# Eight projection tiles, the score copies and the diagonals change place in the order of a sparse-attention stage

## The edit

It takes eight tiles out of the scoring of blocks 3 to 7 (1, 1, 1, 2 and 3 tiles) and adds them to the last group, which grows from 15 to 23. It puts the copy of a finished chunk to S behind the second relu of the next chunk, where it stood behind the first. It makes the diagonal matrix of block i+1 at the ninth step of block i's scoring, where it stood after that scoring's last step; the diagonals of blocks 0 and 1 stay at the head of the list.

```diff
-    FILL = (2, 4, 2, 3, 4, 5, 6, 7, 15)
+    FILL = (2, 4, 2, 2, 3, 4, 4, 4, 23)
...
         for n, (c, p) in enumerate(self.idx_steps(i)):
             ticks.append(("idx", i, n))
-            if p == 0 and c > 0:
+            if p == 1 and c > 0:
                 ticks.append(("S", i, c - 1))
+            if n == 8 and i < NB - 1:
+                ticks.append(("diag", i + 1, 0))
             if n == 0 and i >= 3:
                 ticks.append(("fin", i - 3, 1))
...
-        return ticks + [("S", i, i)] + done + ([("diag", i + 1, 0)] if 1 <= i < NB - 1 else [])
+        return ticks + [("S", i, i)] + done
```

## The computation

```python
h = rms_norm(x, norm_gain); proj = h @ w_in          # split into columns
# A: gMLP  (a_u, a_v, a_z)      y_a = (gelu(a_u) * spatial(a_v) * silu(a_z)) @ w_branch_a
# M: attention into 256 memory tokens
# B: sparse attention, per block of 128 queries:
rel   = relu(einsum('bthd,bsd->bths', iqb, ik) * IDX_DIM ** -0.5)   # 16 indexer heads of 64
score = einsum('bth,bths->bts', iwb, rel)                           # weighted sum over the heads
score = where(causal, score, -inf)
_, sel = top_k(score, 256)                                          # keys kept per query
p = softmax(where(valid, q @ k_sel * B_HEAD_DIM ** -0.5, -inf))     # 8 heads, 2 KV heads
y_b = ((p @ v_sel) * silu(b_z)) @ w_branch_b
merged = sigmoid(g_a) * y_a + sigmoid(g_b) * y_b + sigmoid(g_m) * y_m
x = x + merged @ w_out
```

## Where the time went without the edit

| | |
|---|---|
| time, median of 3 runs | 2056.18 us |
| profiled execution: own time, span of its slowest core | 2057.2 us, 2055.6 us |
| TensorE busy | 1831.4 us (89%) |
| VectorE busy | 956.3 us (47%) |
| ScalarE busy | 918.5 us (45%) |
| GpSimd busy | 413.9 us (20%) |
| mean granted TensorE clock of the eight cores | 0.964 to 0.969 |

### Its profile

The page is one execution under the profiler, slowest core; times in us unless marked ns, Lnnn a source line. Parts: engine busy times, 40 slices in busy tenths (PEclk is TensorE's granted clock), DMA queues, the critical chain, the costliest instruction groups (busy, mean ns, idle before and its releaser), DMA issues.

```text
span 2055.6 us, 29675 instructions; the slowest of 8 cores (2049.1 to 2055.6 us)
## 1 busy us (share of the span) xinstructions
PE 1831.4 (89%) x9472; PEld 845.1 (41%) x9472; DVE 956.3 (47%) x1439; ACT 918.5 (45%) x1504; POOL 413.9 (20%) x525
## 2 busy tenths in 40 slices
PE   0999997877888989899985887998999999999999
PEld 0777543222232323324432443444444444444444
DVE  3788322588888789595894011227311111111111
ACT  2788335576777787786623522843111111111000
POOL 0254545120110101000130100135131221212200
PEclk9999999988999999999997998999999999999999
DMA  9457971431121202031033399360866447646692
GB/s 215 149 202 212 152 116 59 55 49 24 28 32 21 32 1 22 6 31 17 1 42 45 72 129 123 42 92 12 116 84 87 62 67 93 87 62 108 106 219 80
DMA packets 136371, 162.00 MB, mean 79 GB/s; under 512 B 5920, under 2 KB 120864, under 8 KB 131616
## 3 DMA queue, kind: packets, MB, share of 16 engines
q0 software_dynamic: 113760, 94.83, 36.0%
q1 hardware_dynamic: 17568, 55.81, 8.6%
q10 hardware_dynamic: 4896, 9.46, 1.3%
HBM read 242.33 MB, written 12.58 MB: 124 GB/s over the span
## 4 chain that ended last, share of the span: by engine, by line
PE 72%; DVE 13%; issue 5%; DMA 4%; ACT 3%; POOL 1%; DVEq 0%; ACTq 0%; POOLq 0%; SPq 0%
PE ps L343 46%; DVE junkb L1053 7%; PE ps L985 6%; PE ps L928 5%; PE ps L969 4%; DMA wkv<-w_in 2%; PE ps L1095 2%; PE ps L1111 2%; PE ps L1097 2%; PE ps L1110 2%; DMA wl<-w_in 2%; ACT relu L998 2%; PE ps L424 1%; DVE bis L1057 1%; DVE xs L566 1%
## 5 line engine op out<-in xcount | busy, mean ns | idle before, releaser
L343 PE MATMUL ps<-hT,wl 128*128 128x512 bf16 x2048 | 470.4, 385 | 18.5 <-DMA wl<-w_in 18.5
L1053 DVE TENSOR_SCALAR_CACHE_REDUCE junkb<-S,bis 128x512 uint8<-128x512 f32 (+7 forms) x160 | 418.0, 2613 | 19.5 <-DVE bis L1057 0.3
L998 ACT ACTIVATE relu<-ps 128x1024 bf16<-128x1024 f32 x288 | 289.0, 1025 | 87.1 <-PE ps L969 86.4
L343 PEld LDWEIGHTS ps<-hT,wl 128*128 128x128 bf16 x2048 | 202.6, 99 | 267.3 <-issue 32.9
L1638 ACT ACTIVATE sg<-ps 128x512 f32<-128x512 f32 x96 | 57.2, 597 | 435.2 <-PE ps L343 435.1
L928 PE MATMUL ps<-hT,wf 128*128 128x512 bf16 x768 | 211.3, 386 | 0.1
L1118 ACT ACTIVATE P<-ps 128x512 bf16<-128x512 f32 x288 | 165.4, 597 | 56.3 <-PE ps L1111 56.2
L985 PE MATMUL ps<-relu,diag 128*128 128x512 bf16 x576 | 181.8, 399 | 0.0
L1654 DVE TENSOR_TENSOR sg<-ps,sg 128x512 f32<-128x512 f32 x64 | 44.3, 692 | 287.0 <-PE ps L343 287.0
L969 PE MATMUL ps<-ikT,iqb 64*128 64x512 bf16 x576 | 115.9, 402 | 62.9 <-ACT relu L998 48.4
L1095 PE MATMUL ps<-qb,kT 128*128 128x512 bf16 x288 | 109.1, 379 | 17.7 <-ACT P L1118 17.7
(11 more groups left out here) (195 smaller groups left out, 2219.2 us busy)
## 6 DMA issues: line engine op xcount, KB each, us to landing
wl<-w_in POOLq DMA_DIRECT2D x18, 2048.0 KB, 20.2
x<-xall SPq DMA_DIRECT2D x32, 1024.0 KB, 6.4
wf<-w_in POOLq DMA_DIRECT2D x16, 1024.0 KB, 12.4
wq<-w_in POOLq DMA_DIRECT2D x4, 2048.0 KB, 26.7
wl<-w_mkv POOLq DMA_DIRECT2D x4, 2048.0 KB, 29.2
wl<-w_out POOLq DMA_DIRECT2D x4, 2048.0 KB, 22.6
xo<-xown SPq DMA_DIRECT2D x32, 256.0 KB, 7.9
y<-ot ACTq DMA_DIRECT2D x32, 256.0 KB, 4.9
```

What stands on the lines that cost most here:

```text
L343: i = e.matmul(self.bank(b)[:, 0:n], lhsT=lhs(k), rhs=rhs(k), start=(k == 0), stop=(k == kc - 1))
L998: e.activation(out=self.relu_of(i, n), in_=self.psum[:, b0:b0 + 2, :], func=AF.Relu).then_inc(self.ACT.mark("relu", i, n), 1)
L1053: e.tensor_scalar(out=self.junkb[:, 0:nk], in0=Sv, scalar1=mid, scalar2=0.0, op0=ALU.is_ge, op1=ALU.add, accum_out=cnt).then_inc(DVE.mark( ...
```

## Forecast, written ahead of the run

TensorE was taken to pace the scoring of blocks 4 to 7. Their gains of 4.1, 7.2, 11.4 and 15.6 sum to 38.3 us, less 4 for ScalarE and 1 for the last search, about 33: 2023 us, between 2012 and 2037.

## Measured

The edit saved 1.4% of the run time.

| | before | after |
|---|---|---|
| time, median | 2056.14 us | 2027.43 us |
| profiled execution: own time, span of its slowest core | 2057.2, 2055.6 us | 2027.92, 2026.3 us |
| TensorE busy | 1831.4 us | 1831.7 us |
| VectorE busy | 956.3 us | 954.0 us |
| ScalarE busy | 918.5 us | 915.3 us |

The ratio is 0.986, with a 95% interval of 0.9837 to 0.9882: 28.7 us less, inside the range and 4.4 us above the point of the prediction. The engines are busy for the same time to within 3.2 us; what has gone is waiting. (Some executions of the kernels here ran on part of the cores at a lower granted clock and took up to 284 us longer; the ratios leave most of these out.)

What follows compares the result with a forecast made beforehand.

Steps and rivals of the forecast that it cites:

- The main cause: Scoring of blocks 4 to 7 runs at TensorE's pace; eight tiles, 28.0 us, move into its 27.96 us wait beside the last search.
- The search slack: VectorE idles 4.13, 13.58, 16.81 and 21.16 us before the masks of blocks 3 to 6; scoring gains count only that far.
- The last search: Beside block 7's search, eight more tiles just fill TensorE's wait; cost there 0 to 1 us, counted as 1 us.
- The step that failed: Scoring of blocks 4 to 7: each late chunk copy costs TensorE 0.73 us; one pair on, the whole 0.73 us is gained.
- These two deductions: Block 4's 6.4 us cut to its slack, 4.1; 4 us off because ScalarE's relus and copies come close to setting the pace.
- The diagonals were counted at nothing: Earlier diagonals gain nothing: the early one that TensorE waits for lies beside a search not done by then.
- The way to a slower kernel: 19 tiles behind block 6's attention run dry on weights; five loads, 12.4 us each, 62 us: about 2085 us; chance 0.03.

## Review

### Why the prediction came out right, and where its terms were wrong

The kernel took 2027.43 us where 2023 us, between 2012 and 2037, was predicted, and 2056.14 us before; the ratio is 0.986, interval 0.9837 to 0.9882.

**The main cause** is that TensorE set the pace while blocks 4 to 7 were scored, and idled beside the last search, so that work moved out of the one place cost almost nothing in the other. The prediction said so, and the traces show it. Eight projection tiles, 27.3 us of matmuls (65.78 us for 19 tiles, 38.52 for 11), now run beside that search; TensorE's wait for it fell from 27.96 to 2.74 us and the stretch up to the last mask grew by only 1.6 us. The scoring of blocks 4 to 7 with its attentions became 33.4 us shorter. With the tiles alone moved the kernel was 19.5 us faster (ratio 0.9905, 0.9883 to 0.9926), of 28.7 us in all; the rest came from the later score copies, which gain only in company of the tiles.

**The search slack held.** The prediction let each block gain no more than VectorE had been idle before its masks, and gave blocks 4 to 7 4.1, 7.2, 11.4 and 15.6 us, less 4 us in all for ScalarE. Measured were 3.4, 6.1, 10.3 and 13.7 us, and VectorE still waits 3.1 to 11.2 us for TensorE at the masks of blocks 3 to 6.

**Where the 4.4 us to the forecast went.** Scoring gave 33.4 us where 34.3 were counted. The last search cost 1.6 where 1 was counted. The 2.0 us lost in front and the 0.6 us behind the last mask were not in the sum at all. That makes 29.3 us of span, 28.7 by the median, where 33 were forecast.

**The step that failed is the one that counted 0.73 us of TensorE's time for each later chunk copy, as a term of its own beside the tiles.** The copy moved alone gained nothing: ratio 1.0004 (0.9993 to 1.0014). A tile of 16 matmuls at two to a step ends in the same step as a chunk of eight, so ScalarE had two copies behind the same relu. With the score copy out of the way the tile's copy waited instead, 1.18 us, and TensorE still stopped 0.67 us in each chunk. That the wait, and not ScalarE's load, is the cost was shown with all tiles left in place and both copies moved back in the order, the score's by one step and the tile's by two: neither copy waits, a chunk takes 10.34 us where it took 11.13, and the profiled execution took 2037.93 against 2057.2 us (ratio 0.9945, 0.9906 to 0.9983). In the change itself fewer projection matmuls to a step move the tile's end away from the chunk's end, and only then does the later score copy pay: tiles and copies without the diagonals give 31.3 us in the scoring of blocks 4 to 7, the tiles alone 17.6, the score copies alone 0.7. 12 to 13 us belong to the two together.

**The sum was close in part by luck.** In the change the tiles came out in full: TensorE was busy 24.6 us less while blocks 4 to 7 were scored, and seven tiles at 3.5 us had been counted. (Moved alone they gave 17.6 us there: the busy time fell by 19.9 us only, at a lower granted clock, and TensorE's waits for ScalarE didn't fall.) The copies' term did not: TensorE's waits for ScalarE's relus fell from 32.0 to 21.5 us, 10.5 us, where 0.73 us at each of 22 chunk ends, 16 us, had been counted, because the tiles' own copies go on stopping it. Against that the prediction had cut block 4 by 2.3 us to VectorE's slack, though 3.09 us of slack were left there, and had taken off 4 us because ScalarE would come near to setting the pace, though it had room even with all tiles in place. These two deductions have about the size of what the copies fell short.

**The diagonals were counted at nothing,** because the early one that TensorE waited 5.68 us for lies beside a search that isn't done by then. That reason holds: with the diagonals earlier TensorE no longer waits for that one, and waits 10.3 us for the search of block 0 instead. By time no run tells the diagonals from nothing (moved alone: ratio 1.0015, 0.9996 to 1.0034; left alone beside the other two parts: 0.9852 against 0.986). But they have a cost that the prediction didn't see. GpSimd's list has no scoring steps, so GpSimd goes on as soon as its own waits allow, and builds diagonals while VectorE searches. Two fall into the search of block 0, where one did before, and hold VectorE for 4.49 and 3.49 us; the masks of blocks 0 and 1 come 3.1 us later. The search of block 2 then has none and catches up, but a later diagonal meets the making of its mask, 4.39 us where it was 1.92, and the first copy of that mask comes 2.0 us late. In return the search of block 3 has no diagonal in it. With tiles and copies moved and the diagonals left alone, block 2's mask came 2.45 us earlier, but VectorE had no slack left at block 3's mask, where the whole change leaves it 3.09 us, and at the last mask the lead was down to 0.3 us.

**The way to a slower kernel did not come about.** The prediction feared that 19 tiles in a row would run dry on weights, at 12.4 us for each of five loads. They ran 65.78 us without a gap.

What stays open is the 0.6 us behind the last mask, and why the granted clock of a stretch differs between the traces; each trace is one execution on one core, so that 1 to 2 us in a stretch prove little. That the tiles gain because they fall into the wait beside the search is read from the traces; putting them where TensorE has no wait wasn't tried. Nor was moving the tiles together with both copies, the score's and the tile's, so whether the tiles add their full share to the 19.8 us that the two copies give in scoring by themselves isn't known.

### What to carry to other kernels

Work moved out of a stretch that one engine paces, into that engine's wait elsewhere, gains what the neighbours' slack allows; read both the hole and the slack from the trace before you move it. Here ScalarE served two streams in order and stopped at whichever of its copies had to wait, so a wait taken away from one copy was worth nothing while another copy in the same place waited for the same engine: put each far enough back that its operand is done when its turn comes. And do not add the gains of edits that touch the same stop: here they were 19.5 us and nothing alone, and 30.4 us together.

### What the runs showed of the hardware

A diagonal on GpSimd (3.62 us, two operands in SBUF) stopped a VectorE instruction over one column, both of whose inputs are in SBUF, that otherwise takes 0.22 us. In the changed kernel:

```profile
408.08 3.62 POOL L1015 TENSOR_TENSOR diag<-ident,iwf 128x2048 bf16<-128x2048 bf16 x1
```

```profile
408.24 3.49 DVE L1059 SCALAR_TENSOR_TENSOR bis<-bis,wtab 128x1 f32<-128x1 f32 x1
```

Both end at 411.7 us. The count over S itself, with S as its one tensor input, was not stretched: its 160 instructions took 418.0 us before and after. The Trainium skill, "SBUF — State Buffer", section "Who interferes with whom", says that a VectorE instruction with two SBUF inputs contends with a GpSimd instruction that reads SBUF, and that one with a single SBUF input outside the two-port modes does not; these rows agree. The instructions that make the mask have S as their one tensor input as well, and were held all the same, 4.39 us for two that take 1.15 us where GpSimd does nothing beside them; whether they run in a two-port mode no row shows. So a search made of many tiny instructions can lose most of the length of a GpSimd instruction at one of them, and the place of such an instruction matters even where its result is needed much later.
